# Copies of two weight quarters in PSUM, and two pairs of the feed-forward stage in the plain form

**Trace summary.** One profiled execution on the slowest core, in us unless ns is written; L12 is line 12 of the kernel. 1 busy time (PEld: TensorE's weight loads), 2 busy tenths in 40 slices (PEclk: granted clock), 3 DMA queues, 4 the chain that ended last, 5 costly groups with the idle time before them and its releaser, 6 DMA issues.

```text
span 2895.2 us, 55288 instructions
## 1 busy us (share of the span) xinstructions
PE 2726.0 (94%) x22788; PEld 2377.6 (82%) x22788; DVE 1795.3 (62%) x2038; ACT 1256.5 (43%) x1691; POOL 1286.8 (44%) x529
## 2 busy tenths in 40 slices
PE   7999999998999999989899997999999998999996
PEld 6778877888889887778888986898978787789895
DVE  5766555337667654546766767584853563859485
ACT  6576663334333344533433334342435552434243
POOL 3354444125455424351545544454623361446462
PEclk9999999999999999999999998999999999899998
DMA  5122122223231222001223121323213201132330
GB/s 199 45 81 74 44 103 73 102 88 127 93 115 61 88 97 88 31 32 59 111 93 115 61 88 61 117 88 117 109 38 106 79 2 48 71 117 88 117 116 31
DMA packets 34605, 244.09 MB, mean 84 GB/s; under 512 B 3856, under 2 KB 3904, under 8 KB 6208
## 3 DMA queue, kind: packets, MB, share of 16 engines
q1 hardware_dynamic: 32544, 232.88, 21.8%
q0 software_dynamic: 1824, 7.93, 0.8%
HBM read 238.63 MB, written 2.16 MB: 83 GB/s over the span
## 4 chain that ended last, share of the span: by engine, by line
PE 45%; issue 26%; POOL 22%; DVE 5%; ACT 1%; POOLq 0%; DMA 0%; DVEq 0%; SPq 0%; ACTq 0%
POOL wl L2401 16%; PE ps L2924 7%; PE ps L3014 6%; PE ps L2163 6%; PE ps L2106 5%; POOL hl L2396 3%; PE ps L2155 3%; PE ps L3004 2%; PE ps L2969 2%; PE ps L3187 2%; PE ps L3138 2%; PE ps L2256 1%; PE ps L2241 1%; PE ps L2227 1%; POOL wl L1705 1%
## 5 line engine op out<-in xcount | busy, mean ns | idle before, releaser
L1705 POOL TENSOR_TENSOR wl<-raw,wh 128x2048 fp32r<-128x2048 f32 x60 | 274.9, 4582 | 521.3 <-ACT wh L2458 463.3
L2401 POOL TENSOR_TENSOR wl<-raw,wh 128x1024 fp32r<-128x1024 f32 (+1 forms) x108 | 311.3, 2884 | 331.8 <-ACT wh L2479 331.8
L2401 POOL TENSOR_TENSOR wl<-rawf,wh 128x1024 fp32r<-128x1024 f32 (+1 forms) x112 | 298.3, 2665 | 216.4 <-ACT wh L2479 216.4
L3004 PE MATMUL ps<-xh,wh 128*128 128x256 f32 x1280 | 368.0, 287 | 14.3 <-DVE sum L2679 7.0
L3004 PE MATMUL ps<-xl,wh 128*128 128x256 f32 x1280 | 363.9, 284 | 0.0
L3004 PE MATMUL ps<-xh,wl 128*128 128x256 f32 x1280 | 363.5, 284 | 0.0
L3004 PE MATMUL ps<-th,wh 128*128 128x256 f32 x960 | 284.6, 296 | 64.8 <-DVE sum L2679 44.6
L2479 ACT ACTIVATE wh<-rawf 128x1024 fp32r<-128x1024 f32 (+1 forms) x168 | 172.1, 1036 | 352.3 <-DVE rawf L2658 175.1
L2479 ACT ACTIVATE wh<-raw 128x1024 fp32r<-128x1024 f32 (+1 forms) x168 | 172.8, 1035 | 317.6 <-DVE raw L2658 157.1
L3004 PE MATMUL ps<-th,wl 128*128 128x256 f32 x960 | 282.2, 294 | 0.0
L3004 PE MATMUL ps<-tl,wh 128*128 128x256 f32 x960 | 282.1, 294 | 0.0
(11 more groups left out here) (447 smaller groups left out, 6907.4 us busy)
## 6 DMA issues: line engine op xcount, KB each, us to landing
raw<-stream SPq DMA_DIRECT2D x152, 1024.0 KB, 4.8
rawf<-stream SPq DMA_DIRECT2D x64, 1024.0 KB, 4.8
btw<-bias_rows POOLq DMA_DIRECT2D x2, 1536.0 KB, 9.1
x<-x_in SPq DMA_DIRECT2D x4, 512.0 KB, 5.9
x<-x_in POOLq DMA_DIRECT2D x2, 1024.0 KB, 8.4
out<-x SPq DMA_DIRECT2D x4, 512.0 KB, 2.6
sgp<-sg POOLq DMA_DIRECT2D x2, 640.0 KB, 4.2
cst<-consts SPq DMA_DIRECT2D x1, 1108.0 KB, 11.1
```

Source lines behind the costliest of these rows:

```text
L1705: nc.gpsimd.tensor_tensor(wl[:, p, :], raw[:, p, :], wh[:, p, :].bitcast(F32), ALU.subtract).then_inc(s["chunk_lo"], 1)
L2401: gp.tensor_tensor(quad_part(q, True)[:, c], quad_source(q)[:, c], quad_part(q, False)[:, c].bitcast(F32), ALU.subtract).then_inc(s["quad_ ...
L3004: mm = te.matmul(ps[:, bank, 256 * m:256 * m + 256], quad_part(q, low)[:, c], r[:, k, :], start=(fresh and m + k + n == 0), stop=(m == 1 a ...
```

**Timings so far.**

- median of 3 runs: 2901.19 us
- lowest of them: 2899.22 us
- the profiled execution, its own time: 2896.88 us
- span of its instructions: 2895.2 us
- mean granted TensorE clock: 0.974 of full speed
- busy: TensorE matmul, VectorE, ScalarE, GpSimd: 2726.0, 1795.3, 1256.5, 1286.8 us

**Task.**

```
def swiglu_half(x, w1, w3, w2):
    return 0.5 * ((jax.nn.silu(x @ w1) * (x @ w3)) @ w2)

for l in range(DEPTH_2):                       # 2 layers
    x = layer_norm(ALPHA * x + swiglu_half(x, ffn1_w1[l], ffn1_w3[l], ffn1_w2[l]), ln1_g[l], ln1_b[l])
    ...                                        # projections, three mixers, output projection, layer_norm
    x = layer_norm(ALPHA * x + swiglu_half(x, ffn2_w1[l], ffn2_w3[l], ffn2_w2[l]), ln3_g[l], ln3_b[l])
```

**Modification.**

1. **Two pairs in the plain form.** Pair 1 is no longer a seven-product pair: TensorE's `ffn` first runs two more chunks with `chunk_t` (48 matmuls of 512 tokens each). ACT rounds them whole, DVE takes their rests (`rest_chunk`, 128 x 2048) and gates both pairs (`first_gated`). Pair 2 is the first with seven products, and the x differences come before all that on DVE.
2. **Copies in PSUM.** From pair 3 on ACT copies A11 and A22 of a pair into PSUM banks 0 to 3 (two copies of 128 x 1024 a pair). The four sums, and the rests of A11, S2 and A22, take an operand from there, and S2 is written there. The silus are written to PSUM as well, so that `gated` has an operand in PSUM.
3. **Who takes which rest.** DVE: A11, S2, A22. POOL: A12, S3, S1, S4, and all tiles of the down stages.
4. **PSUM banks.** Products of all pairs share banks 4, 5, 6 (before: two sets of three in turn). Product A11 waits for the pair before to be gated in its first half, S1 for its second half.
5. **Rings.** `ring` skips one place at each down stage, so the ends of the stage free the places for the next chunks one tile earlier; ACT rounds the next chunk after tile 5 and not 6.
6. **The end of the stage.** POOL's `next_rests` waits until the sum of squares has its sixth addition. ACT waits for the layer's parameters behind the first feed-forward stage.

```
-    if kind == "pair":
-        return "dve" if n in (S2, S3, S4) else "pool"
-    return "dve" if (n % 2 if m < 2 else n == 1) else "pool"
+    return "dve" if kind == "pair" and n in (A11, S2, A22) else "pool"
...
+def ring(q):
+    return (4 + q + sum(q >= at for at in PIECE_AT.values())) % 5
...
+            if m > FIRST_PAIR and (n == S2 or of_low and n in (A11, A22)):
+                return psum_quad(n == A22)
...
-            def next_rests(l, off):
+            def next_rests(l, w, off):
+                pool.wait_ge(s["ln_square_sum"], sq_no(l, w) + 6)
...
+                def copied(i, b):
+                    act.wait_ge(*ffn_landed(l, w, FFN_STREAM.index(("pair", i, b))))
+                    if i == FIRST_PAIR + 1:
+                        act.wait_ge(evac[1], n_evac(l, 1, off) + 2)
+                    if b == 0:
+                        act.wait_ge(*quad_summed(l, w, i - 1, S4))
+                        act.wait_ge(*low_ready(l, w, PAIR_AT[i - 1] + S2))
+                    else:
+                        act.wait_ge(*low_ready(l, w, PAIR_AT[i - 1] + A22))
+                    ac.activation(psum_quad(b), pair_half(i, b, b), ACT.Copy).then_inc(s["quad_copy"], 1)
...
@@ ACT, ffn: its order @@
                 ac.activation(exp_root[:, :], cols[:, 0:1], ACT.Silu)
+                round_chunk(l, off + 2, 0)
+                first_silu(0)
                 act.wait_ge(s["x_parts"], l * 24 + w * 16 + 8)
                 hi(0)
-                for m in range(3):
-                    x_sum(m)
+                x_sum(0)
+                round_chunk(l, off + 3, 1)
+                hidden_round(0)
+                x_sum(1)
+                x_sum(2)
                 hi(1)
                 hi(2)
...
+                    if kind == "pair" and not last and n in (A11, S2):
+                        copied(m + 1, int(n == S2))
+                    if kind == "down" and m < 2 and n in (1, 2):
+                        copied(PIECES[m + 1][0], n - 1)
...
@@ ACT, the layers' loop @@
-                act.wait_ge(s["layer_params_in"], l * 16 + 16)
                 ffn(l, 0)
+                act.wait_ge(s["layer_params_in"], l * 16 + 16)
...
@@ DVE, ffn: quad_sum @@
-                    a, b = pair_half(i, 0, 0), pair_half(i, 0, 1)
-                    c, d = pair_half(i, 1, 0), pair_half(i, 1, 1)
+                    own = i > FIRST_PAIR
+                    a, d = (psum_quad(0), psum_quad(1)) if own else (pair_half(i, 0, 0), pair_half(i, 1, 1))
+                    b, c = pair_half(i, 0, 1), pair_half(i, 1, 0)
...
@@ DVE, ffn: a pair @@
-                        product_done(i, A11)
-                        quad_sum(i, S4)
 
                         product_done(i, S2)
                         dve.wait_ge(*pair_acted(l, w, i, 1))
-                        add(i, 1, sum2[:, :, :], product1[:, :, :])
+                        add(i, BANK_C, sum2[:, :, :], product1[:, :, :])
+                        quad_rest(q + A22)
                         if f:
                             quad_sum(f, S3)
-
-                        quad_rest(q + S4)
-                        if f:
                             quad_sum(f, S1)
+                            quad_rest(q + 7 + A11)
 
                         product_done(i, S3)
...
-                        quad_rest(q + 7 + 1)
+                        if f:
+                            quad_rest(q + 7 + S2)
...
                         product_done(i, S4)
-                        add(i, 2, silu_t[:, :, 256:512], sum2[:, :, :])
-                        quad_rest(q + 7 + 3) if low_by(q + 7 + 3) == "dve" else None
+                        add(i, BANK_E, sum_c12[:, :, :], sum2[:, :, :])
+                        if f:
+                            quad_sum(f, S4)
                         gated(i, 1)
...
@@ TensorE, product @@
-                if o == A11 and i > 2:
-                    pe.wait_ge(*pair_acted(l, w, i - 2, 3))
+                if o == A11 and i > FIRST_PAIR:
+                    pe.wait_ge(*pair_step(l, w, i - 1, HIDDEN0))
+                    if first_of:
+                        pe.wait_ge(*piece_added(l, w, first_of[0] - 1, 6))
+                if o == S1 and i > FIRST_PAIR:
+                    pe.wait_ge(*pair_step(l, w, i - 1, HIDDEN1))
...
@@ TensorE, ffn @@
+                off = (OFF_UP1, OFF_UP2)[w]
+                for p in range(2):
+
+                    pe.wait_ge(evac[p], n_evac(l, p, off) + 1)
+                    chunk_t(l, off, 2 + p, p)
```

More of the change, by code:

```diff
@@ L331 @@
     "quad_hi": "ScalarE has rounded a quadrant of a pair of chunks, or of a sum of such, or a tile's weights of a down stage, or a sum of x's quadrants",
-    "quad_lo_dve": "the lo part of one of these that VectorE makes, T1 and T2 first",
-    "quad_lo_pool": "and of one that GpSimd makes, T4 second, T3 fourth",
+    "quad_lo_dve": "the lo part of one of these that VectorE makes, T1 and T2 first, T3 fifth",
+    "quad_lo_pool": "and of one that GpSimd makes, T4 first",
+    "quad_copy": "A11, then A22 of a pair in PSUM",
     "quad_used": "TensorE is through with a quadrant's product, or with a tile of a down stage",
-    "quad_sum": "sums of a pair's quadrants: S3, S1, S2, S4; those of x's, T1, T2, T4, T3, stand behind pair 1's S1",
+    "quad_sum": "sums of x's quadrants, T1, T2, T4, T3; then of the pairs' quadrants: S3, S1, S2, S4",
     "product_act": "ScalarE's steps of a pair: the first product in SBUF, silu of C11, then of C12",
@@ L359 @@
     "ln_scaled": "a tile times gain / std",
-    "ln_x": "ScalarE has written a tile of x",
+    "ln_x": "ScalarE has written a tile of x, 8 at first for those of the first block",
     "ln_hi": "its hi part",
@@ L2436, in _ @@
                 ffn(l, 0)
[L2437 to L2438 removed]
+                next_rests(l, 0, OFF_IN)
+                pool.wait_ge(s["ln_x"], l * 24 + 16)
                 pool.dma_start(sgp[:, :], sg[bass.ds(l, 1)].rearrange("a p n -> (a p) n")).then_inc(s["spatial_params_in"], 16)
@@ L2444, in _ @@
                 ffn(l, 1)
-                next_rests(l, PER)
-                pool.wait_ge(s["ln_x"], l * 24 + 24)
+                next_rests(l, 2, PER)
+                pool.wait_ge(s["ln_x"], l * 24 + 32)
         @block.scalar
@@ L2535, in ffn @@
                             hidden_round(m)
-                    if kind == "pair" and n == A11 and m - 1 in PIECES[piece_of(m)] and m > 1:
-                        hidden_round(m - 1)
+                    if q + AHEAD < QN:
+                        hi(q + AHEAD)
+                    if kind == "pair" and not last and n in (A11, S2):
+                        copied(m + 1, int(n == S2))
+                    if kind == "down" and m < 2 and n in (1, 2):
+                        copied(PIECES[m + 1][0], n - 1)
             def squares(l, w, tiles, evicted=None):
@@ L2589, in down_end @@
                 root_table(l)
+                act.wait_ge(s["quad_used"], g - 1)
+                half(l, after + 1, 0)
                 act.wait_ge(s["quad_used"], g)
-                half(l, after + 1, 0)
                 squares(l, w, (7,), evicted)
@@ L2647, in quad_sum @@
                     elif o == S1:
+                        if own:
+                            dve.wait_ge(*quad_copied(l, w, i, 1))
                         dve.wait_ge(*quad_summed(l, w, i, S3))
@@ L2988, in product @@
                     pe.wait_ge(*pair_step(l, w, i, {S3: U2, A22: U3, S4: C22}[o]))
-                if i == 1 and o in (S1, S2, A22, S3):
+                if i == FIRST_PAIR and o in (S1, S2, A22, S3):
                     pe.wait_ge(*x_low_ready(l, w, (S1, S2, A22, S3).index(o)))
@@ L2997, in product @@
                     rh, rl = T_HI[t], T_LO[t]
-                bank = bank_of(i) + {A11: 0, A12: 0, S2: 1, S3: 1, A22: 1, S1: 2, S4: 2}[o]
+                bank = {A11: BANK_A, A12: BANK_A, S2: BANK_C, S3: BANK_C, A22: BANK_C, S1: BANK_E, S4: BANK_E}[o]
                 fresh = o in (A11, S2, S1)
```

231 lines of the change are left out of this document (117 added, 114 removed).

**Predicted.** VectorE reading two SBUF operands takes turns with GpSimd, making TensorE wait. Gains of 59.2, 52.6 and 26.4 sum to 138 us, 135 after 3 kept back: 2896.9 to 2761.9, plus 4.3 gives 2766 us, range 2748 to 2806.

**Effect.** The kernel now needs 4.8% less time.

The changed kernel takes 2759.84 us (median of 4 runs, 2755.3 to 2760.88), the kernel before took 2900.2 us beside it (median of 4): a ratio of 0.9515, 95% interval 0.9497 to 0.9534. One of these four runs took 7146.6 us, unlike any other of that kernel; the ratio leaves it out, and without it the median is 2899.2. The forecast was 2766 us with a range of 2748 to 2806. The profiled execution took 2755.3 us with a span of 2753.3, against 2896.9 and 2895.2.

A forecast was written before the change was run, and what follows sets the result against it.

The forecast's parts named there:

- The starts: Start of each feed-forward stage: two plain chunks replace pair 1 in seven products, 59.2 us gained over four stages.
- The stall in layer 1: Layer 1's first stage: TensorE waits 1.4 us for chunk 2, behind ScalarE's table load, rounding and VectorE's rest.
- The pairs: Seven-product pairs: with an operand in PSUM VectorE and GpSimd stop taking turns, no stall inside pairs, 52.6 us gained.
- the eight windows of four: Eight windows of four pairs in a row, 86.04 to 88.64 us each against 80.60 unstalled; their excess sums to 52.6 us.
- The two slacks: Inside a pair: gating is ready 1.2 us before the next A11, U3 1.8 us before it is needed.
- The ends: End of each feed-forward stage: last addition of squares takes 0.7 us, not 4.57; 26.4 us gained over four windows.
- the 3 us that it kept back: Off the 138 us sum: 3 us for the clock behind the 1.4 us stall and for handovers, leaving 135.
- The 4.3 us: Whole kernel: the median of the runs lies 4.3 us above the profiled execution, taking 2761.9 to 2766.
- A: Pairs: turns stay although an operand is in PSUM, 25.0 us a pair, 116 us over 24 pairs, 2882 us; chance 0.04.
- B: Pairs: longer handovers make a new wait before the next A11, 1.5 us a pair, 36 us, 2802 us; chance 0.12.
- C: Starts: chunk 2's rest takes turns with GpSimd or comes late in all four stages, 18 us, 2784 us; chance 0.09.
- D: Pairs: ScalarE's copies into PSUM are dear, costing beyond 0.9 us extra each; 2961 us at 6 us a copy; chance 0.03.

The follow-up runs named there:

- number 12: Changed kernel with two ScalarE lines exchanged, rounding chunk 2 before loading the table for silu; 2760.19 us, ratio 0.9529 to the kernel before.
- number 10: Changed kernel with ScalarE's wait for the layer's parameters put ahead of the feed-forward stage again; 2765.48 us, ratio 0.9549 to the kernel before.
- number 5: Changed kernel with quarters, S2 and silu's results all back in SBUF, order and banks kept; 2815.94 us, ratio 0.9727 to the kernel before.
- number 2: Kernel before with one edit, GpSimd waiting for the sixth addition of squares before the next chunk's rest; 2871.33 us, ratio 0.9910.
- number 9: The changed kernel again with no edit; 2758.12 us, ratio 0.9519 to the kernel before.
- number 8: Changed kernel with every ScalarE copy into PSUM made three times; 2793.91 us, ratio 0.9650 to the kernel before.
- number 1: Changed kernel without GpSimd's wait for the sixth addition of squares before the next chunk's rest; 2772.91 us, ratio 0.9572 to the kernel before.

**Why the prediction was right.**

**The starts**, forecast 59.2 us gained. Before: 32.25 + 2 x 35.42 + 44.50 = 147.6. After, by the windows above: 21.74 + 21.76 + 23.47 + 21.76 = 88.7. Gain 58.9. The stall in layer 1 is 1.42, as forecast, but by another hand: the prediction had ScalarE's table and rounding set it, and it is VectorE's fourth difference, 0.6 us later (number 12). By ScalarE alone the stall would have been 0.8; that the number fits is luck. The worth of taking the parameters' wait out, which the prediction didn't price by itself, is 6 us of the 58.9 (number 10). No run puts pair 1 back into seven products, so the rest of the 58.9 is read from the windows and not shown by an edit of its own.

**The pairs**, forecast 52.6. All pairs are now at 20.15. Pairs 2 to 10 of the four stages took 53.5 us more in the kernel before than in the changed one, by the starts of their products in the traces: 0.3 in each stage's pair 2, which the eight windows of four left out, is most of the difference to 52.6. The step "every VectorE operation has an operand in PSUM, so the turns are gone" is what number 5 tests: 54.9 us come back in the pairs without the move. Durations taken for what no row showed were right: ScalarE's write into PSUM 1.01 to 1.03 us (taken 1.04), VectorE's 1.23 (taken 1.22). The two slacks: the first gating ends at 780.50 and the next A11 starts at 781.69, 1.2 as forecast; U3 ends at 773.94 and A22 starts at 775.93, 2.0 for 1.8. GpSimd's rests take 2.40 and not 2.34, and TensorE never waits for one in a pair. The extra cycles of an operation out of PSUM that the prediction quoted from the Trainium skill ("VectorE: DVE Perf Modes", the table of errata-adjusted cycles) don't show here either: 1218 ns out of PSUM at the median of 96 rests, 1226 for the 12 out of SBUF.

**The ends**, forecast 26.4. The windows are 4.57, 4.57, 4.56 and 4.56 against 44.9 before: 26.6 gained, and 25.3 for the wait by itself (number 2). The rest on GpSimd starts 0.24 us behind the sixth addition and isn't wanted for long after.

**The sum.** 58.9 + 53.5 + 26.6 = 139.0. The spans differ by 141.9, that of the second profile of the changed kernel (number 9) by 139.1; what is over is of the size of the 3 us by which the mixer ahead of the fourth stage differs between these two. The prediction came out 6 us high: the 3 us that it kept back for the clock behind the 1.4 us stall and for handovers measured 0.1 (chunk 2 took 11.00 us for 10.88), pair 2's 1.2 were left out, and the mixer of the profiled execution was on the short side of its 3 us. The 4.3 us that the prediction put between the profiled execution and the median came from three runs with the one of 7146.6 us among them; in the changed kernel they were 4.5.

**The rivals.** A (turns stay although an operand is in PSUM) is out by L2696 and L2701, 1230 ns at most with GpSimd's rests beside them. B (a new wait in each pair) is out by 36 pairs without one; what it feared exists, 1.2 and 2.0 us away. C (chunk 2's rest late) happens once, as forecast. D needs copies 1.3 us longer each before it starts (number 8); they are at 1.02, where the prediction took 1.04.

**What to carry to other kernels.**

In these traces VectorE and GpSimd are one resource while VectorE reads two operands from SBUF and GpSimd reads from SBUF too; count their load together, and move one operand of VectorE's to PSUM where ScalarE has time for a copy. Measure such a move with all of its parts undone at once: undone one by one they showed 18.6 and 4.9 us of 59.8, since slack hides each alone. When a short operation on the path stands beside a long rest that nobody needs yet, one wait on the long one's side gives the time back (25 us for one line here).

**What the runs showed of the hardware that was not expected.**

What a wait of TensorE costs on top of itself is no fixed share of it. The same chunk of 48 matmuls took 10.88 us undisturbed, 11.0 behind waits of 1.35 and 1.42 us, 12.61 (granted clock 0.86) behind 2.71 and 13.20 (0.82) behind 5.48. But the 1.86 us at the end of a stage (number 1) were followed by a window of 6.24 in place of 4.57 at a clock of 0.73. And in number 5 the same wait of 2.50 us, in 12 pairs that do the same work, was followed by a product A22 of 3.13 us from its first matmul's start to its last one's end in seven and of 4.4 to 4.65 in five. Windows of two such pairs, a slow one and one at full clock:

```profile
763.20:787.73 24.53, 22.02 (x169) 21.82 (x169) 20.15 (x14) 9.63 (x11) 15.33 (x6) 0.93 0.22 87
893.56:917.10 23.54, 20.68 (x169) 20.27 (x169) 21.39 (x15) 9.61 (x11) 14.38 (x6) 1.00 0.23 91
```

That 1.3 to 1.5 us came and went between pairs of one execution, with no difference in the work that the trace shows; what decides it stays open. The kernel before has the same thing: of its 16 waits of 1.8 us ahead of A22 seven were followed by a slow A22, as in the earlier trace rows, and nine were not, and pair 4 was slow in three stages and not in the fourth. So two of the four pairs in the window of 88.64 took 24.0 us each, 3.9 more than 20.15, for a wait of 1.8 us.
